# Prompt's and sample's differential attention in one block, the prompt's two query tiles ahead of the sample's step in each slot

### What does this kernel compute?

```python
def diff_attend(q, q_pos, k, v, k_pos, lam):
    s = jnp.einsum('bqhmd,bkhmd->bhmqk', q, k, preferred_element_type=jnp.float32)
    s = s * (A_HEAD_DIM ** -0.5)
    mask = (k_pos[None, :] // CHUNK) <= (q_pos[:, None] // CHUNK)
    p = jax.nn.softmax(jnp.where(mask, s, NEG), axis=-1)
    w = p[:, :, 0] - lam * p[:, :, 1]
    return jnp.einsum('bhqk,bkhe->bqhe', w.astype(v.dtype), v)
```

### What does the change do?

Both blocks become one, `fused_attention`, of 32 slots. A slot takes two query tiles of one head of the prompt (a big one, 8 to 5 blocks of keys, and a small one, 1 to 4) and one step of the sample (two key tiles of a stream, and a share of the values of the stream before; the first four slots take two steps). On every engine the prompt's part of the slot is queued first, then the whole of the sample's step. The two maps of a tile take turns in one score buffer per tile size. Transposes, the small tile's output, the sample's scores and the next head's keys and queries rotate through three PSUM banks in a fixed order (`bank_uses`); `take` waits until a bank's last user has been copied out. Rings of cache tiles have three places instead of four, and the loops are unrolled.

```diff
--- before.py
+++ after.py
@@ -1767,6 +1767,690 @@
+PAIRS, SLOTS, KINDS = 8, 32, 2
+TR_BANKS = 3
+def tile_of(n, kind):
+    return (7 - n % 4, n % 4)[kind]
+def key_groups(n, kind):
+    t = tile_of(n, kind)
+    return [(k, min(4, t + 1 - k)) for k in range(0, t + 1, 4)]
+def decode_steps(n):
+    return (2 * n, 2 * n + 1) if n < 4 else (n + 4,)
+PROBS_OF = ((0,), (1,), (2, 3), (4,))
+VALUES_OF = ((), (0, 1), (2, 3, 4), (5, 6, 7, 8))
...
+    for n in range(SLOTS):
+        d, *more = decode_steps(n)
+        if n:
+            uses += turned(n - 1, 0, 0)
+            uses += turned(n - 1, 1, 0)
+        uses += [("O", n - 1)] if n else []
+        if n // 4 + 1 < PAIRS:
+            uses += [("kq", n // 4 + 1, 2 * (n % 4) + x) for x in range(2)]
+        for e in (d, *more):
+            uses += selected(e) + keys(e, 0) + keys(e, 1) + probs(e) + scored(e)
+    uses += turned(SLOTS - 1, 0, 0) + turned(SLOTS - 1, 1, 0) + [("O", SLOTS - 1)]
+    uses += [("sel", 7, g) for g in range(2)]
+    return {key: (i % TR_BANKS, i // TR_BANKS) for i, key in enumerate(uses)}
...
+def fused_attention(nc, core, tag, q_rows, k_rows, v_rows, k_new, v_new, k_cache, v_cache, o_rows):
...
+        QT, KR, VR = SEQ // P, 3, 3
+        use = bank_uses(False)
+        kst = sb("kq_dup", [P, QT, 2, 2, 64])
+        vr = sb("v_rows", [P, 2, QT, P])
+        khi, klo = sb("kT_hi", [P, 2, 2, SEQ], F32R), sb("kT_lo", [P, 2, 2, SEQ], F32R)
+        q2 = sb("qT", [P, 2, 2, SEQ], F32R)
+        pr = [sb("probs_big", [P, 2, SEQ]), sb("probs_small", [P, 2, HALF])]
+        wT = [sb("wT_big", [P, SEQ]), sb("wT_small", [P, HALF])]
...
+        kc, vc = sb("k_tiles", [P, KR, D]), sb("v_tiles", [P, VR, D])
+        kT = sb("key_T", [P, KT, 2 * P])
+        sc, dp = sb("scores", [P, 2, NKEY]), sb("dec_probs", [P, 2, NKEY])
+        pT = sb("probs_T", [P, CT + 1, 2, P])
...
+        S = [ps("s_big", [P, 2, HALF]), ps("s_small", [P, 1, HALF])]
+        O, OB = ps("o", [P, P]), ps("ob", [P, 2, P])
+        bank = [ps(f"turn{i}", [P, 4, P]) for i in range(TR_BANKS)]
...
+        @block.sync
+        def _(sp):
...
+            for n in range(SLOTS):
+                p, k = n // 4, n % 4
+                for d in decode_steps(n):
+                    for t in range(2):
+                        load_k(2 * d + t + KR)
+                    if d >= 4:
+                        for t in VALUES_OF[d % 4]:
+                            if t < CT:
+                                load_cv((d // 4 - 1) * CT + t + VR)
+                if k == 0 and 1 <= p < PAIRS - 1:
+                    load_v(p + 1)
+                if k == 1 and p + 1 < PAIRS:
+                    b, n_ = use["kq", p + 1, 3]
+                    sp.wait_ge(s_fill[b], n_ + 1)
+                    load_kq(p + 1, False)
+                if k == 3 and p + 2 < PAIRS:
+                    b, n_ = use["kq", p + 1, 7]
+                    sp.wait_ge(s_fill[b], n_ + 1)
+                    load_kq(p + 2, True)
...
+        @block.tensor
+        def _(pe):
+            def take(key):
+                i, n = use[key]
+                if n:
+                    pe.wait_ge(s_free[i], n)
+                return bank[i], s_fill[i]
...
+            def scores(n, kind, m):
+                t, p, par = tile_of(n, kind), n // 4, n // 4 % 2
+                if n % 4 == 0 and kind == 0 and m == 0:
+                    for j in range(8):
+                        i, c = use["kq", p, j]
+                        pe.wait_ge(s_free[i], c + 1)
+                if 2 * n + m:
+                    pe.wait_ge(s_e[kind], 2 * n + m)
+                keys = (t + 1) * P
+                for k0 in range(0, keys, HALF):
+                    w = min(HALF, keys - k0)
+                    out = S[kind][:, k0 // HALF, 0:w]
+                    q = q2[:, par, m, t * P:(t + 1) * P]
+                    pe.matmul(out, q, khi[:, par, m, k0:k0 + w], start=True, stop=False)
+                    ins = pe.matmul(out, q, klo[:, par, m, k0:k0 + w], start=False, stop=True)
+                    if k0 + w == keys:
+                        ins = pe.matmul(out[:, w - P:w], ident_r[:], mask_r[:], start=False, stop=True,
+                                        skip_group_check=True)
+                ins.then_inc(s_s[kind], 1)
+            def weights(n, kind):
+                pe.wait_ge(s_w[kind], n + 1)
+                for x, (k0, cnt) in enumerate(key_groups(n, kind)):
+                    out, filled = take(("T", n, kind, 0, x))
+                    for y in range(cnt):
+                        ins = pe.transpose(out[:, y, :], pr[kind][:, 0, (k0 + y) * P:(k0 + y + 1) * P], core.ident)
+                    ins.then_inc(filled, 1)
+            def values(n, kind):
+                t, par = tile_of(n, kind), n // 4 % 2
+                if kind:
+                    out, filled = take(("O", n))
+                    out = out[:, 0, :]
+                else:
+                    out, filled = O[:], s_pv
+                    if n:
+                        pe.wait_ge(s_oe, n)
+                if n % 4 == 0:
+                    pe.wait_ge(s_vd[par], 16 * (n // 8 + 1))
+                for x in range(len(key_groups(n, kind))):
+                    i, c = use["T", n, kind, 0, x]
+                    pe.wait_ge(s_free[i], c + 1)
+                for k in range(t + 1):
+                    ins = pe.matmul(out, wT[kind][:, k * P:(k + 1) * P], vr[:, par, k, :], start=k == 0, stop=k == t)
+                ins.then_inc(filled, 1)
...
+            def decode_front(d):
+                if d % 4 == 0 and d >= 8:
+                    select(d // 4 - 2)
+                keys(d, 0)
+            def decode_probs(d):
+                if d >= 4:
+                    for pair in PROBS_OF[d % 4]:
+                        probs(d // 4 - 1, pair)
+            def decode_back(d):
+                if d < 32:
+                    decode_scores(d // 4, d % 4)
+                    if d % 4 == 3:
+                        decode_scores(d // 4, 4)
+                if d >= 4:
+                    for t in VALUES_OF[d % 4]:
+                        decode_values(d // 4 - 1, t)
+            for j in range(8):
+                kq_unit(0, j)
+            for x in range(2):
+                for g in range(2):
+                    new_rows(x, g)
+            pe.wait_ge(s_c, 2)
+            for n in range(SLOTS):
+                if n:
+                    weights(n - 1, 0)
+                scores(n, 0, 0)
+                if n:
+                    weights(n - 1, 1)
+                scores(n, 1, 0)
+                if n:
+                    values(n - 1, 0)
+                scores(n, 0, 1)
+                if n:
+                    values(n - 1, 1)
+                scores(n, 1, 1)
+                if n // 4 + 1 < PAIRS:
+                    kq_unit(n // 4 + 1, 2 * (n % 4))
+                    kq_unit(n // 4 + 1, 2 * (n % 4) + 1)
+                for e in decode_steps(n):
+                    decode_front(e)
+                    keys(e, 1)
+                    decode_probs(e)
+                    decode_back(e)
+            weights(SLOTS - 1, 0)
+            weights(SLOTS - 1, 1)
+            values(SLOTS - 1, 0)
+            values(SLOTS - 1, 1)
+            select(NB - 1)
...
+        def keys_out(eng, copy, b, t, g):
+            i, c = use["K", b, t, g]
+            eng.wait_ge(s_fill[i], c + 1)
+            if 4 * b + t // 2:
+                i_, c_ = use["S", (4 * b + t // 2 - 1) // 4, (4 * b + t // 2 - 1) % 4]
+                eng.wait_ge(s_fill[i_], c_ + 1)
+            copy(kT[:, 4 * g:4 * g + 4, t % 2 * P:(t % 2 + 1) * P], bank[i][:]).then_inc(s_free[i], 1)
...
+        @block.scalar
+        def _(act):
...
+            def decode_front(d):
+                if d % 4 == 0 and d >= 8:
+                    selected(act, copy, d // 4 - 2, 0)
+                if d % 4 == 0 and d >= 4:
+                    decode_exp(d // 4 - 1)
+                if d < 32:
+                    keys_out(act, copy, d // 4, 2 * (d % 4), 0)
+            def decode_middle(d):
+                if d < 32:
+                    keys_out(act, copy, d // 4, 2 * (d % 4) + 1, 0)
+                    keys_out(act, copy, d // 4, 2 * (d % 4) + 1, 1)
+            def decode_back(d):
+                if d < 32:
+                    scores_out(act, copy, d // 4, d % 4)
+                    if d % 4 == 3:
+                        scores_out(act, copy, d // 4, 4)
+                if d % 4 == 3 and d >= 4:
+                    outputs(d // 4 - 1)
...
+            for n in range(SLOTS):
+                if n:
+                    for x in range(len(key_groups(n - 1, 0))):
+                        weights_out(act, copy, n - 1, 0, x)
+                exp(n, 0, 0)
+                if n:
+                    weights_out(act, copy, n - 1, 1, 0)
+                exp(n, 1, 0)
+                exp(n, 0, 1)
+                exp(n, 1, 1)
+                if n // 4 + 1 < PAIRS:
+                    kq_high(n // 4 + 1, 2 * (n % 4))
```

(90 more changed lines are left out.)

315 lines of the change are left out of this document (added).

### Where does the old version spend its time?

The page is one execution under the profiler, slowest core; times in us unless marked ns, Lnnn a source line. Parts: engine busy times, 40 slices in busy tenths (PEclk is TensorE's granted clock), DMA queues, the critical chain, the costliest instruction groups (busy, mean ns, idle before and its releaser), DMA issues. The chain is left out here.

```text
span 3766.4 us, 59284 instructions
## 1 busy us (share of the span) xinstructions
PE 3446.6 (92%) x22922; PEld 2971.8 (79%) x22922; DVE 1698.1 (45%) x2822; ACT 1075.9 (29%) x2054; POOL 478.4 (13%) x188
## 2 busy tenths in 40 slices
PE   8998887887999999999799978868978999999998
PEld 6886776766899999998588867755657899999997
DVE  5423886445444444444212166643432544444445
ACT  3002664433321111112200056642332212221112
POOL 2110000002111111111212100000002111111110
PEclk9999999998999999999889989988999999999999
DMA  4224443973011111110212153427763111111111
GB/s 151 94 83 93 96 94 136 336 275 124 30 38 45 45 45 45 33 45 12 71 59 93 60 100 79 90 57 237 277 225 107 34 45 45 39 39 45 45 50 51
DMA packets 286683, 344.89 MB, mean 92 GB/s; under 512 B 157312, under 2 KB 206496, under 8 KB 286560
## 3 DMA queue, kind: packets, MB, share of 16 engines
q1 hardware_dynamic: 266448, 303.98, 26.1%
q10 hardware_dynamic: 17824, 31.02, 2.3%
q0 software_dynamic: 2304, 8.39, 0.7%
HBM read 299.36 MB, written 43.98 MB: 91 GB/s over the span
## 5 line engine op out<-in xcount | busy, mean ns | idle before, releaser
L879 DVE SCALAR_TENSOR_TENSOR h_rows<-m_dn,m_factor,h_rows 128x512 f32<-128x512 f32 x576 | 429.0, 750 | 313.3 <-PE m_dn L146 313.3
L144 PE MATMUL m_dn<-m_wa,m_wb 128*128 128x512 f32 x1152 | 449.9, 391 | 0.5 <-DVE h_rows L879 0.2
L146 PE MATMUL m_dn<-m_wa,m_wb 128*128 128x512 f32 x1152 | 449.4, 390 | 0.0
L145 PE MATMUL m_dn<-m_wa,m_wb 128*128 128x512 f32 x1152 | 449.3, 390 | 0.0
L863 DVE TENSOR_TENSOR m_rows<-m_rows 128x384 f32<-128x384 f32 x192 | 165.5, 862 | 455.8 <-ACT m_rows L754 455.8
L144 PE MATMUL m_up<-b_xt_hi,m_wa 128*128 128x384 f32 x768 | 258.7, 337 | 7.4 <-DVE m_wb L869 4.5
L144 PE MATMUL m_up<-c_xt_hi,m_wa 128*128 128x384 f32 x768 | 257.7, 336 | 7.4 <-DVE m_wb L869 4.5
L146 PE MATMUL m_up<-b_xt_hi,m_wa 128*128 128x384 f32 x768 | 258.2, 336 | 0.0
L145 PE MATMUL m_up<-b_xt_lo,m_wa 128*128 128x384 f32 x768 | 258.0, 336 | 0.0
L146 PE MATMUL m_up<-c_xt_hi,m_wa 128*128 128x384 f32 x768 | 257.3, 335 | 0.0
L145 PE MATMUL m_up<-c_xt_lo,m_wa 128*128 128x384 f32 x768 | 257.2, 335 | 0.0
(11 more groups left out here) (315 smaller groups left out, 6850.9 us busy)
## 6 DMA issues: line engine op xcount, KB each, us to landing
da_k_tiles<-in_cache_a_k SPq DMA_DIRECT2D x64, 512.0 KB, 5.8
da_v_tiles<-in_cache_a_v SPq DMA_DIRECT2D x64, 512.0 KB, 5.3
m_up_raw<-in_w_up SPq DMA_DIRECT2D x32, 1024.0 KB, 5.3
m_dn_raw<-in_w_down SPq DMA_DIRECT2D x32, 1024.0 KB, 4.9
db_k_tiles<-in_cache_b_k SPq DMA_DIRECT2D x64, 512.0 KB, 5.2
db_v_tiles<-in_cache_b_v SPq DMA_DIRECT2D x64, 512.0 KB, 4.5
qkv_w_raw<-in_w_qkv_a SPq DMA_DIRECT2D x24, 512.0 KB, 3.9
m_rows<-o_scratch SPq DMA_DIRECT2D x18, 512.0 KB, 3.6
```

What stands on the lines that cost most here:

```text
L144: pe.matmul(out, lh, rh, start=start, stop=False)
L145: pe.matmul(out, lh, rl, start=False, stop=False)
L146: return pe.matmul(out, ll, rh, start=False, stop=stop)
L879: dve.scalar_tensor_tensor(hc, dns[n % 3], r2[:, r:r + 1], hc, ALU.mult, ALU.add).then_inc(s_de, 1)
```

### How fast was the old version?

| | |
|---|---|
| measured time, median of 3 | 3768.46 us (3766.77 to 3770.17) |
| span of the profiled execution | 3766.4 us |
| TensorE (PE) busy | 3446.6 us, 92% |
| VectorE (DVE) busy | 1698.1 us, 45% |
| ScalarE (ACT) busy | 1075.9 us, 29% |
| GpSimd (POOL) busy | 478.4 us, 13% |
| DMA | 344.89 MB, mean 92 GB/s |

### What was expected?

In-order engine queues were taken to bound each slot: 32 slots 540 us, plus loads 25, tail 8, doubled steps 22, minus 18, some 575 against 535; plus 10 for clock. Forecast 3,815 us, range 3,745 to 3,875.

### Did it help?

Run time went up by 2.4%.

The changed kernel took 3858.23 us (median of 4 runs, 3855.78 to 3861.57) against 3768.36 us before (median of 4 here): a ratio of 1.024, 95% interval 1.0226 to 1.0255, or 89.9 us. The forecast was 3,815 us.

What follows compares the result with a forecast made beforehand.

Steps and rivals of the forecast that it cites:

- the direction: Whole kernel: slower likeliest, chance 0.73; within 0.2% 0.07; faster by over 0.2% 0.20.
- The waiting for banks: In each slot the cache's key transposes wait for VectorE, two shared banks being held; TensorE idles some 3 us.
- The loads: Block's loads: only the first loads are priced, about 25 us; no term for later loads of the next head.
- nearly 17 us a slot: Average slot of the fused block: chain of 15.8 us, with hand-overs nearly 17, 540 us for 32 slots.
- The clock: TensorE in the fused block: idle gaps cost clock, a 512-column product took 0.63 us after a wait; some 10 us added.
- The base of the sum: The two attention stages before the change: taken as 535 us, prompt 280 and sample 255.
- the other terms of the sum: Around the 32 slots: tail 8 us, four doubled sample steps 22, last head without a next one saves 18.
- "Nothing overlaps the sample's scores and values": End of each slot: keys' copies (about 1.9 us) and the sample's scores and values (about 3.4) overlap with nothing.
- The other side: Engines slide past one another across slots: 14.5 us a slot, kernel near 3,730 us; chance of faster 0.20.

### Why the direction was right and the amount half of it

**What happened.** The kernel became 89.9 us slower because each slot queues the transposes that prepare the next head's keys and queries directly ahead of the sample's key transposes. The preparations hold two of the three shared PSUM banks until VectorE has made their low parts (the second of the two parts into which keys and queries are split), and VectorE makes them last, behind the maxima and combines (the weighted differences of the two softmax maps) of both query tiles. So TensorE stood still in nearly every slot that prepares a head, 16 times for the banks (up to 3.4 us at a time) and 13 times, after the start, for the preparation's own late loads (up to 4.8 us), and then went on in part at the lower clock. With only the preparation moved behind the sample's key and probability transposes, and everything else in the changed order, the kernel took 3772.54 us: 85.7 of the 89.9 us are gone.

**The waiting for banks: right in kind and in size.** The prediction chained maximum, exponential, second scores, combine and low part, and said that the sample's key transposes wait some 3 us a slot for banks held by the preparation. The trace of the change has that wait, 44.6 us in 16 waits, so 2.8 us each; with the late loads out of the way there are 27 of them, 3.0 us each.

**The loads: not in the sum.** In the other slots TensorE waited for the next head's keys or queries, 49.4 us after the start. Their loads are queued behind the slot's cache loads, which wait for the end of the slot. The prediction did not price these waits, and this is the step that failed inside the block. It forecast nearly 17 us a slot. Over the 24 slots that have one step of the sample and a next head to prepare (440.12 to 878.56 us), a slot took 18.3 us in the mean. With these loads put ahead of the cache loads, and nothing else changed, it took 17.1 (442.00 to 852.21 us), and the kernel 3830.94 us, 27.3 us less; the waits for low parts rose from 44.6 to 80.3 us at the same time. The two waits lay over each other, and the loads alone account for less than a third of the loss. With the preparation moved they were no problem, though they stayed where the change had put them.

**The clock: its size stays open.** The prediction added some 10 us for products at the lower clock; the product of 0.63 us that it gives for this stands in a stretch of the kernel before at a granted clock of 0.55 (487.90 to 491.60 us), where the mean of such a product was 0.41. TensorE's busy time in the attention was 449.45 us at a mean granted clock of 0.88; the same 4,256 products and transposes took 414.36 us at 0.96 with the preparation moved, 19 of the 35 us less in the 512 key transposes (90.4 and 71.2 us). The 35 us are an estimate of what the clock cost against that order, since busy time hangs on more than the clock: the order with the sample's step spread among the prompt's operations was busy 407.96 us at 0.94. That the forecast lacked them is not shown: with the loads early a slot took 17.1 us, as forecast, at a clock still of 0.89 over the block.

**The base of the sum: too long.** The 535 us taken for the two blocks before ran to 870 us of the span, but the next block began its loads at 850.18, 515 us after the start at 335. That hid 20 us of the loss. Counted in the same way, to the next block's first load at 937.10, the new block took 602 us; forecast were 575 and 10 for the clock. These two misses, 20 and 17 us, make 37 of the 43 us between forecast and result; the rest lies in the rounding of the forecast and between one profiled launch and the median. Into the 17 us go the late loads (27.3) and the hand-over to the next block, 9.5 instead of 3.3 us, which was not foreseen either and stayed at 9.5 us in both better orders; by that reckoning the other terms of the sum were together some 16 us too high, and hid as much.

**"Nothing overlaps the sample's scores and values": true of the change, but not because of the order of the two parts.** The prediction took it for a loss that the prompt's part is queued whole ahead of the sample's. With the prompt's scores, softmax and products still ahead and only the preparation moved, VectorE's low parts run beside the sample's scores and values, and the time equals that of the order in which the sample's step is spread among the prompt's operations (3772.54 and 3774.71 us). Once the preparation was out of the way, spreading the sample's step made no difference that these runs show.

**The other side.** For a faster kernel the prediction named 3,730 us at 14.5 us a slot. No order tried came near that time. With the preparation moved, the 24 slots came to 15.0 us each (430.97 to 791.54 us), but the block with its hand-over then takes 515 us (335 to 850.07), as long as the two blocks before and not 20 us less, as it would seem against the base of 535. TensorE still idles 93 us of its stretch of 507 us (83 of 510 before): it waits for copies of keys (26.6 us ahead of the probabilities, 22.7 us ahead of further keys). So one block brought no gain in any order tried, and the place of the preparation made a loss of it. Whether the overlap would have paid without these new waits is not shown.

Not separated: whether the wait for the low parts comes more from the held banks or from the low parts' place behind the combines on VectorE. The move of the preparation changed both.

### What carries over to other kernels?

When several stages share a small rotation of buffers, the order of use decides who waits for whom: a user whose buffer comes free only at the end of a long chain on another engine must not stand directly ahead of one that needs the next buffers at once. Look in the waits for the engine that releases a buffer, not for the one that fills it. A wait that is taken away may have covered another of nearly the same length (49.4 us of load waits went, 35.7 us of bank waits came), and the place of a load in its queue goes with the order of its consumers: the edit that brought 27.3 us in one order cost 12.9 us in the other. When a stretch is forecast from a sum, take the base to the same event on both sides, as to the first load of the next block; here the base alone was 20 us off.

### What did the runs show of the hardware?

In the slot shown of the changed kernel TensorE stood 2.66 us before 652.43. The granted clock, which in the rows goes between 0.5 (1.2 GHz) and 1.0 (2.4 GHz), was 1.00 from 642.57 to 652.43 us, 0.50 from 653.10 to 659.80 and 0.98 from there to the slot's end. The sixteen score products of the sample took 1.94 us in the stretch at 0.50; with the preparation moved they took 1.07 at 1.00. The twelve key transposes before them took 2.64 us, against 1.47 at 1.00; most of them ran at 0.50, and a part of the difference is the wait for the second low part. Shorter stops were followed by the lower clock as well: with the preparation moved it was 0.50 from 651.56 to 653.30, behind stops of 0.90 and 1.50 us. Over the block the granted clock was 0.88 in the mean, against 0.95 before and 0.96 with the preparation moved. The Trainium skill, in "TensorE: Matmul & The Clock Gate", section "HAM oscillation — how this bites in real kernels", tells of a matmul kernel whose TensorE waits for DMA behind each tile's products, falls back to the lower clock and begins the next tile at it. The trace here agrees in kind, with stops for banks: from 1.00 to 0.50 after 2.66 us.

Four loads of 256 KB, in pieces of 64 numbers, took 6.55 us from the first to the last in the load queue (from 661.85), and TensorE got to the work that needs them 10.1 us after the first was issued. Three cache tiles of 512 KB left the same queue in 1.28 us (from 660.53).

The hand-over from the fused block to the next took 9.5 us in the change and in both better orders, and 3.3 us from the sample's block before. What makes it longer was not tried, nor whether it matters that the last store comes from another queue.
